# Rounding the operands of the block products one product at a time in a two-layer decoder step

### What is the reference?

```python
def rmsnorm(x, g):
    xf = x.astype(jnp.float32)
    y = xf * lax.rsqrt(jnp.mean(xf * xf, axis=-1, keepdims=True) + EPS)
    return (y * g.astype(jnp.float32)).astype(x.dtype)

def swiglu(x, w_gate, w_up, w_down):        # w_gate, w_up: 1024 x 2688
    return (jax.nn.silu(x @ w_gate) * (x @ w_up)) @ w_down

def decoder_layer(x, state, norm_gains, ...):
    g = norm_gains
    x = x + 0.5 * rmsnorm(swiglu(rmsnorm(x, g[0]), ffn1_w_gate, ffn1_w_up, ffn1_w_down), g[1])
    mix, new_state = token_mixer(rmsnorm(x, g[2]), state, ...)
    x = x + rmsnorm(mix, g[3])
    x = x + 0.5 * rmsnorm(swiglu(rmsnorm(x, g[4]), ffn2_w_gate, ffn2_w_up, ffn2_w_down), g[5])
    return x, new_state
```

### What does the change do?

The stage buffer grows from two chunks to all four, so that all chunks can be mixed before any operand is rounded. The rounding and the low parts then go by product (k), each over four chunks in one instruction, with a wait of TensorE for each product instead of each chunk. The orders of ScalarE, GpSimd and VectorE change accordingly.

```diff
-        stage = at("stage", [P, 2, 4, HT], F32, h_at + (EARLY_H + 6) * nbytes([P, T], F32))
+        stage = at("stage", [P, 14, HT], F32, h_at + (EARLY_H + 6) * nbytes([P, T], F32))
...
+        def x_whole(k):
+
+            return {A11: stage[:, 0:4, :], A12: stage[:, 4:8, :], A22: stage[:, 8:12, :], A11MINUS21: x_ops_f[:, 2, :, HT:T],
+                    A22MINUS21: x_ops_f[:, 3, :, HT:T], MIXED2: x[:, 0:4, HT:T], MIXED4: x[:, 4:8, HT:T]}[k]
+
+        def x_parts(k):
+
+            home = {A11: x_first[:], A12: x_ops[:, 0], A22: x_ops[:, 1], A11MINUS21: x_ops[:, 2], A22MINUS21: x_ops[:, 3],
+                    MIXED2: x_r[:, 0:4, :], MIXED4: x_r[:, 4:8, :]}[k]
+            return home[:, :, 0:HT], home[:, :, HT:T]
...
+        X_ORDER = (A11, A22MINUS21, MIXED2, A12, A11MINUS21, MIXED4, A22)
...
-                splits(n_up, n_up + 14)
+                splits(n_up, n_up + 16)
                 low(0)
                 low(1)
-                splits(n_up + 14, n_up + 17)
+                splits(n_up + 16, n_up + 18)
                 low(2)
-                splits(n_up + 17, n_up + 21)
+                splits(n_up + 18, n_up + 22)
                 low(3)
-                splits(n_up + 21, n_up + UP_PLAIN)
+                splits(n_up + 22, n_up + UP_PLAIN)
...
-                if before_chunk:
-                    before_chunk(c)
...
                     pe.wait_ge(w_low, PRODUCTS * done + k + 1)
+                    if w == 0:
+                        pe.wait_ge(x_op_ready, ops0 + k + 1)
...
-        def act_x_operands(act, l, which, c):
+        def act_x_operand(act, l, which, k):
 
             done = 2 * l + which
-            b = c % 2
-            act.wait_ge(x_normed, 8 * done + 2 * c + 2)
-            act.activation(x_first[:, c, 0:HT], stage[:, b, 0, :], ACT.Copy).then_inc(x_op_hi, 1)
-            act.activation(x_ops[:, 0:2, c, 0:HT], stage[:, b, 2:4, :], ACT.Copy).then_inc(x_op_hi, 1)
-            act.wait_ge(x_mixed, 12 * done + 3 * c + 1)
-            act.activation(x_ops[:, 2:4, c, 0:HT], x_ops_f[:, 2:4, c, HT:T], ACT.Copy).then_inc(x_op_hi, 1)
-            act.wait_ge(x_mixed, 12 * done + 3 * c + 3)
-            act.activation(x_r[:, c:DC:4, 0:HT], x[:, c:DC:4, half(1)], ACT.Copy).then_inc(x_op_hi, 1)
+            if k in (A11, A12, A22):
+                act.wait_ge(x_normed, 8 * done + (7 if k == A11 else 8))
+            else:
+                act.wait_ge(x_mixed, 12 * done + {A22MINUS21: 10, MIXED2: 12, A11MINUS21: 10, MIXED4: 12}[k])
+            act.activation(x_parts(k)[0], x_whole(k), ACT.Copy).then_inc(x_op_hi, 1)
...
             silu(0)
+            high(14)
             silu(1)
-            act_x_operands(act, l, which, 0)
+            high(15)
             h_high(0)
+            high(16)
+            silu(2)
             h_high(1)
-            high(14)
-            silu(2)
-            high(15)
-            act_x_operands(act, l, which, 1)
-            high(16)
+            high(17)
+            high(18)
             h_high(2)
-            high(17)
-            act_x_operands(act, l, which, 2)
-            high(18)
+            high(19)
+            act_x_operand(act, l, which, A11)
+            act_x_operand(act, l, which, A22MINUS21)
+            high(20)
+            act_x_operand(act, l, which, MIXED2)
             silu(3)
-            high(19)
-            high(20)
+            high(21)
+            high(22)
+            act_x_operand(act, l, which, A12)
             h_high(3)
-            high(21)
-            act_x_operands(act, l, which, 3)
-            high(22)
-            silu(4)
+            act_x_operand(act, l, which, A11MINUS21)
             high(23)
             high(24)
+            silu(4)
+            act_x_operand(act, l, which, MIXED4)
+            high(25)
+            act_x_operand(act, l, which, A22)
+            high(26)
             h_high(4)
-            high(25)
-            high(26)
-            silu(5)
             high(27)
             high(28)
+            silu(5)
...
-            def x_lows(c):
...
+            def x_low(k):
+                hi, lo = x_parts(k)
+                dve.wait_ge(x_op_hi, PRODUCTS * done0 + X_ORDER.index(k) + 1)
+                dve.tensor_tensor(lo, x_whole(k), hi.bitcast(F32), ALU.subtract).then_inc(x_op_ready, 1)
...
             x_mix(0)
             up(0)
             up(1)
-            x_lows(0)
             gate(2)
             x_mix(1)
+            x_mix(2)
             up(2)
-            x_lows(1)
-            x_mix(2)
+            x_mix(3)
             gate(3)
-            x_lows(2)
+            x_low(A11)
+            x_low(A22MINUS21)
+            x_low(MIXED2)
             up(3)
-            x_mix(3)
+            x_low(A12)
+            x_low(A11MINUS21)
             gate(4)
-            x_lows(3)
             w_mix(0, (0,))
-            up(4)
+            x_low(MIXED4)
             w_mix(0, (1,))
             w_lower(0, 0)
+            x_low(A22)
+            up(4)
             w_lower(0, 1)
             w_lower(0, 2)
             gate(5)
```

More of the change, by code:

```diff
@@ L1003, in pe_step, with pe_product @@
             return mm
-        def pe_product(pe, n, low, k, bank, first, before_chunk=None):
+        def pe_product(pe, n, low, k, bank, first):
             for c in range(4):
@@ L1126, in pe_ffn @@
                 pe_unit(pe, i % 3, n_up + 2 * i, (lambda c: c == 7 and pe_pre_sum(pe, v)) if i == OPEN else None)
-            ops0 = 28 * (2 * l + which)
+            ops0 = PRODUCTS * (2 * l + which)
             for w in range(PAIRS):
@@ L1132, in pe_ffn, with product @@
                 z, first_col, second_col = ZS[w % 2], FIRST_COLS[w % 2], SECOND_COLS[w % 2]
-                def product(k, bank, before_chunk=None):
+                def product(k, bank):
                     pe.wait_ge(w_low, PRODUCTS * done + k + 1)
-                    pe_product(pe, n + k, w_slot(w, k, after), k, bank, k in (A11, A22MINUS21, A12), before_chunk)
+                    if w == 0:
+                        pe.wait_ge(x_op_ready, ops0 + k + 1)
+                    pe_product(pe, n + k, w_slot(w, k, after), k, bank, k in (A11, A22MINUS21, A12))
                 if w == 0:
@@ L1146, in pe_ffn @@
                     pe.wait_ge(h_scaled, f0 + PLAIN_TILES + w - 1)
-                product(A11, z, (lambda c: pe.wait_ge(x_op_ready, ops0 + 7 * c + 7)) if w == 0 else None)
+                product(A11, z)
                 product(A22MINUS21, second_col)
@@ L2391, in x_mix @@
             def x_mix(c):
-                b = c % 2
+                low = 12 + c % 2
                 if which == 1 and c == 0:
@@ L2397, in x_mix @@
                     dve.wait_ge(cs_stored, 16 * HC * (l + 1))
-                for j in range(2):
-                    dve.scalar_tensor_tensor(stage[:, b, 2 * j:2 * j + 2, :], halves(x[:, c + 4 * j, :]), gain(l, 4 * which, c + 4 * j),
+                for j, out in enumerate((stage[:, c:low + 1:low - c, :], stage[:, 4 + c:9 + c:4, :])):
+                    dve.scalar_tensor_tensor(out, halves(x[:, c + 4 * j, :]), gain(l, 4 * which, c + 4 * j),
                                              pair(3), ALU.mult, ALU.mult).then_inc(x_normed, 1)
@@ L2401, in x_mix @@
                 dve.wait_ge(x_normed, 8 * done0 + 2 * c + 2)
-                dve.tensor_tensor(x_ops_f[:, 2:4, c, HT:T], stage[:, b, 0:4:3, :],
-                                  stage[:, b, 1:2, :].broadcast_to([P, 2, HT]), ALU.subtract).then_inc(x_mixed, 1)
+                dve.tensor_tensor(x_ops_f[:, 2:4, c, HT:T], stage[:, c:9 + c:8, :],
+                                  stage[:, low:low + 1, :].broadcast_to([P, 2, HT]), ALU.subtract).then_inc(x_mixed, 1)
                 dve.wait_ge(x_put[c // 2], 32 * (done0 + 1))
@@ L2405, in x_mix @@
                 dve.wait_ge(x_mixed, 12 * done0 + 3 * c + 1)
-                dve.scalar_tensor_tensor(x[:, c, half(1)], x_ops_f[:, 3, c, HT:T], -1.0, stage[:, b, 0, :],
+                dve.scalar_tensor_tensor(x[:, c, half(1)], x_ops_f[:, 3, c, HT:T], -1.0, stage[:, c, :],
                                          ALU.mult, ALU.subtract).then_inc(x_mixed, 1)
                 dve.wait_ge(x_mixed, 12 * done0 + 3 * c + 2)
-                dve.scalar_tensor_tensor(x[:, 4 + c, half(1)], x[:, c, half(1)], -1.0, stage[:, b, 2, :],
+                dve.scalar_tensor_tensor(x[:, 4 + c, half(1)], x[:, c, half(1)], -1.0, stage[:, 4 + c, :],
```

### What does the profiler show before the change?

The page is one execution under the profiler, slowest core; times in us unless marked ns, Lnnn a source line. Parts: engine busy times, 40 slices in busy tenths (PEclk is TensorE's granted clock), DMA queues, the critical chain, the costliest instruction groups (busy, mean ns, idle before and its releaser), DMA issues.

```text
span 2133.0 us, 45510 instructions
## 1 busy us (share of the span) xinstructions
PE 2096.6 (98%) x18864; PEld 2044.2 (96%) x18864; DVE 1343.7 (63%) x2147; ACT 1000.9 (47%) x2031; POOL 789.9 (37%) x645
## 2 busy tenths in 40 slices
PE   8999999999999999999999999999999999999999
PEld 8899999999889989999999999999998899999998
DVE  6999611666457899950189994036554678999313
ACT  5466522534344646652265664235143545566422
POOL 4411374533324431134443113544332354311442
PEclk9999999999999999999999999999999999999999
DMA  5333442322233423343242334333224134233432
GB/s 174 89 100 100 128 110 84 91 71 66 61 93 103 127 85 100 102 128 97 80 138 84 103 100 140 94 89 81 72 61 101 57 114 128 86 103 101 129 90 78
DMA packets 395245, 209.79 MB, mean 98 GB/s; under 512 B 31920, under 2 KB 385472, under 8 KB 395040
## 3 DMA queue, kind: packets, MB, share of 16 engines
q1 hardware_dynamic: 394896, 206.84, 34.3%
q10 hardware_dynamic: 144, 0.06, 0.0%
HBM read 189.18 MB, written 17.67 MB: 97 GB/s over the span
## 4 chain that ended last, share of the span: by engine, by line
PE 83%; DVE 12%; ACT 2%; issue 1%; DMA 1%; POOL 1%; SPq 0%; DVEq 0%; ACTq 0%
PE ps L1001 47%; PE ps L1013 28%; PE ps L1284 1%; DVE x_ops L2420 1%; DVE stage L2399 1%; DVE xn_lo L2222 1%; DVE x_ops L2417 1%; DVE x_ops_f L2402 1%; POOL w_lo L882 1%; DMA w_raw<-in_ffn_w_up 1%; DVE numer L2846 1%; DVE x_r L2422 1%; DVE x L2238 1%; DVE spare L2464 1%; DVE x_first L2415 1%
## 5 line engine op out<-in xcount | busy, mean ns | idle before, releaser
L882 POOL TENSOR_TENSOR w_lo<-w_raw,w_hi 128x512 fp32r<-128x512 f32 (+1 forms) x440 | 578.6, 1325 | 769.2 <-ACT w_hi L1626 767.7
L1001 PE MATMUL ps<-xn_hi,w_hi 128*128 128x272 f32 x2496 | 572.0, 296 | 17.8 <-POOL w_lo L882 13.3
L1001 PE MATMUL ps<-xn_hi,w_lo 128*128 128x272 f32 x2496 | 555.3, 289 | 0.0
L1001 PE MATMUL ps<-xn_lo,w_hi 128*128 128x272 f32 x2496 | 554.2, 289 | 0.0
L1626 ACT ACTIVATE w_hi<-w_raw 128x512 fp32r<-128x512 f32 (+1 forms) x440 | 264.6, 605 | 597.2 <-PE ps L1001 463.0
L1001 PEld LDWEIGHTS ps<-xn_hi,w_hi 128*128 128x128 f32 x2496 | 408.1, 190 | 40.1 <-issue 30.8
L1001 PEld LDWEIGHTS ps<-xn_lo,w_hi 128*128 128x128 f32 x2496 | 409.0, 190 | 0.3
L1001 PEld LDWEIGHTS ps<-xn_hi,w_lo 128*128 128x128 f32 x2496 | 407.1, 190 | 0.0
L1013 PE MATMUL ps<-x_ops,w_hi 128*128 128x272 f32 x1920 | 368.8, 289 | 0.3
L1013 PEld LDWEIGHTS ps<-x_ops,w_hi 128*128 128x128 f32 x1920 | 302.1, 189 | 1.6 <-ACT rstd L1863 1.1
L2204 DVE TENSOR_TENSOR acc<-acc,gs 128x544 f32<-128x544 f32 (+1 forms) x45 | 35.2, 781 | 319.9 <-ACT gs L1696 319.3
(11 more groups left out here) (402 smaller groups left out, 3512.2 us busy)
## 6 DMA issues: line engine op xcount, KB each, us to landing
w_raw<-in_ffn_w_down SPq DMA_DIRECT2D x160, 256.0 KB, 2.8
w_raw<-in_w_in SPq DMA_DIRECT2D x120, 256.0 KB, 2.9
w_raw<-in_ffn_w_gate SPq DMA_DIRECT2D x76, 256.0 KB, 2.9
spare_f<-in_ffn_w_gate SPq DMA_DIRECT2D x64, 256.0 KB, 2.8
spare_f<-in_ffn_w_up SPq DMA_DIRECT2D x64, 256.0 KB, 2.9
w_lo_f<-in_ffn_w_up SPq DMA_DIRECT2D x56, 256.0 KB, 2.9
w_raw<-in_ffn_w_up SPq DMA_DIRECT2D x48, 256.0 KB, 2.9
x_aside<-x SPq DMA_DIRECT2D x16, 544.0 KB, 4.5
```

Of the source, the lines that this page charges most:

```text
L882: pool.tensor_tensor(w_lo[:, q % RING, 0:m], w_raw[:, q % RAW, 0:m], w_hi[:, n % RING, 0:m].bitcast(F32), ALU.subtract).then_inc(w_split, 1)
L1001: mm = pe.matmul(pair(p)[:, a, :], w, z[:, half(a)], start=(k == 0 and j == 0), stop=(k == chunks - 1 and j == 2))
```

### How long did it take before?

| | before |
|---|---|
| median of the runs | 2137.16 us |
| profiled execution | 2134.72 us, span 2133.0 us |
| TensorE busy | 2096.6 us (98%), 18864 matmuls |
| VectorE busy | 1343.7 us (63%) |
| ScalarE busy | 1000.9 us (47%) |
| GpSimd busy | 789.9 us (37%) |
| mean granted clock | 0.996 |

### What did the forecast say?

TensorE, busy 98% of the span, was taken to bound the kernel, so only its waits could be had: 2137.2 - 13.3 (waits on w_lo) - 1 (waits at the products) = about 2123 us, range 2119 to 2131.

### Did it help?

The edit saved 1.1% of the run time.

The changed kernel takes 2114.65 us (median of four runs, 2114.0 to 2116.17) against 2137.81 us before (median of four runs, 2136.04 to 2139.61; the three runs known earlier gave 2137.16 us): 23.2 us less, a ratio of 0.9893 (95% interval 0.9876 to 0.991). It was forecast faster, at 2123 us with a range of 2119 to 2131 us, so the direction was right and the gain, 14 us in the forecast, too small.

What follows compares the result with a forecast made beforehand.

Steps and rivals of the forecast that it cites:

- That the pause would go: Feed-forward stages: TensorE's four waits on GpSimd's w_lo vanish, 2.57 us in the first stage, 13.3 us over the four.
- the sum: Whole kernel: 2137.2 us less 13.3 us of waits on w_lo and 1 us at the products, about 2123 us.
- The small waits at the products: TensorE's waits at the products, 2.2 us on ScalarE and 0.9 us on VectorE, shrink by about 1 us together.
- That VectorE would keep up: Before a stage's first product: VectorE saves 4 to 5 us, more than the 2.57 to 4.0 us asked of it.
- four meetings fewer in a part: VectorE's subtracts, 7 instead of 16, meet GpSimd's four times less in a stage, about 1 us lost at each meeting.
- The way to a slower kernel: Operand work after the fourth chunk's mixing ends 5 us after TensorE arrives: 20 us of new waits, 2144 us; slower 0.06.

### Why was the prediction right in its direction and too small in its size?

**Main cause of the outcome.** Before, each feed-forward part had TensorE stand still for 2.57 to 3.96 us (13.3 us in all) while ScalarE, next in line to round weights, waited for VectorE to mix the next chunk of x, and behind three of the four pauses its clock was at a mean of 0.50 to 0.68 over the next 5 us. The change removes that pause, and it makes VectorE ready early enough that the pause does not come back at the first block product. Both are needed: putting the weights ahead alone took 2132.0 us, since 9.4 us of waits on VectorE then stood at the first products, and the operands by product with the weights late (later than before, with 16.4 us of waits on them) took 2135.6 us. Weights ahead and all chunks mixed first, with the operands still made by chunk, took 2116.0 us against the changed kernel's 2114.65 us (22.0 and 23.2 us less than the kernel before run beside each). So two moves carry the gain, the weights ahead and the mixing of all chunks first. The rounding by product, which gave the change its form, adds 1.2 to 1.4 us by these numbers, less than the runs of one kernel differ.

**That the pause would go: right.** The 13.3 us on GpSimd's low weights are at zero in the trace after, and nothing took their place.

**The step that failed: the sum had no term for the clock.** It took the gain as 13.3 us of waits and 1 us at the products. But the granted clock fell to its lower level (1.2 of 2.4 GHz) at three of the four pauses, and in the 5 us behind them TensorE did 28, 28 and 22 matmuls instead of 42, worth 5.7 us. The trace of before had shown this. TensorE's busy time fell by 5.9 us for the same 18864 matmuls. That the two agree is in part chance: from the second feed-forward part on it fell by 8.4 us, of which 2.7 us stay open, and ahead of that it rose by 2.4 us, as the changed kernel's profiled run had a longer drop of the clock at its start than the kernel before and one in the first token mixer that the kernel before had not. Pauses of 3.67 us and more, put back into the changed kernel, brought the lower clock back in all eight cases. The Trainium skill, "TensorE: Matmul & The Clock Gate", section "What's actually happening", says that a clock gate passes only part of the array's clock pulses when TensorE has not been busy lately; the trace of before agrees, with 0.50 to 0.68 granted behind three of the pauses, and 1.00 behind the shortest, of 2.57 us.

**The small waits at the products: named, undersized.** They were 3.1 us and were expected to shrink by 1 us; 0.7 us are left, 2.4 us less. The three terms of the profiled pair are then 13.3 + 2.4 + 5.9 = 21.6 us against 20.3 us of span, and the rest lies outside these parts (TensorE's wait for the low part of x grew from 3.2 to 4.9 us). The medians differ by 23.2 us, 2.9 us more than the profiled pair. That may be the clock too, as 17 runs of the kernel before were granted 0.994 to 0.997 on average and four of the changed one 0.997 (the profiled one) to 1.000, but no trace shows where.

**That VectorE would keep up: right; the reason given: mostly wrong; its size: right by luck.** The forecast had it that 7 subtracts instead of 16 meet GpSimd less often, four meetings fewer in a part, which with 1 us less in fixed parts makes 4 to 5 us. With the seven cut into 14 the kernel took 2116.5 us, and with all 16 back, but behind the mixing, 2116.0 us. What counts most is where they stand. The same 16 instructions in a part took 84.9 us in all four in the kernel before and 56.5 us there, and the changed kernel's seven take 44.4 us. Of the 64 in the four parts 40 ran long before, each of them beside GpSimd, and 16 behind the mixing; in the changed kernel 12 of its 28 do.

So the meetings fell from ten to three in a part, most of it by the place, and the subtracts saved 10 us in a part. About half of this went elsewhere: VectorE's mixing, more of it now beside GpSimd's work, rose from 39.7 to 48.3 us. VectorE as a whole was busy 22.4 us less (1343.7 to 1321.3 us), 5.6 us in a part, and up to the first product of the first part 4.8 us less (50.2 to 45.4 us), near the estimate. The company of GpSimd was read from the timelines; no run moved GpSimd's work by itself. The Trainium skill, "SBUF — State Buffer", section "SBUF: two separate sides", says that a VectorE operation with two SBUF inputs and a GpSimd one that reads SBUF take a shared pair of ports in turn, each for a whole instruction; a subtract of 0.72 us alone and 1.8 us beside GpSimd in the trace of before agrees.

**The way to a slower kernel did not come about, but it was near.** VectorE was to be late by 5 us at the first product because the operand work starts only after the last mixing. In the changed kernel TensorE had no wait there, with up(4)'s product done 0.3 us before TensorE arrived in the first part. With the seven subtracts cut into 14 it had one, of 0.6 us, in that part.

### What carries over to other kernels?

Price a pause of TensorE as the wait plus what the clock does behind it, and read the granted clock and the matmuls in the few microseconds after each pause before summing. When a wait on one engine is taken away, ask whether the engine that is nearly late behind it (here VectorE, for which TensorE already waited 0.9 us at the first product of the first part) will give the time back: the weights ahead alone gave 5.2 of 23.2 us here, and with the mixing first as well 22.0 us. The subtracts took from 0.72 to 1.8 us by what GpSimd did beside them, so here their order was worth more than their count; look at what the order does to the engine's other work too.

### What did the runs show of the hardware that was not expected?

- Pauses of 2.41 to 2.42 us were followed by a mean clock of 0.66 over 5 us three times, while one of 2.57 us and one of 2.11 us were followed by 1.00. The pauses at 9 to 13 us of each run, ahead of the first part, went both ways too: 2.43 us (0.68) and 2.89 us (0.67) lowered the clock, and 2.79, 2.82, 2.94 and 3.13 us did not. All 12 pauses of 3.3 to 7.8 us inside the seven traces lowered it. The 4.9 to 5.2 us ahead of TensorE's very first work are another case: 1.00 was granted in the 5 us behind them in all seven.
- The clock also fell where TensorE had no pause. In four of the seven traces it went to its lower level for 3 to 4 us once, at the same place of the program in one of the two layers, within 2 us behind a row of narrow matmuls (4x4 and 4x1 in the timeline, 1.9 us in all): in the changed kernel from 533.5 to 537.0 us. In the other three traces it did not.
- In the kernel before, VectorE's operation on line 2399, which reads one input from PSUM, was stretched in none of its 32 instances, the one at 44.1 us beside GpSimd's work included, while the subtract on line 2420, with two inputs from SBUF, was stretched in all 16 (ns min/median/max):

```profile
L2399 DVE SCALAR_TENSOR_TENSOR stage<-x,par,ps x32: 764/772/776, 44.1 to 1819.2; 128x544 f32<-128x544 f32 x32
```

```profile
L2420 DVE TENSOR_TENSOR x_ops<-x_ops_f,x_ops x16: 1787/1806/1875, 53.2 to 1824.8; 128x544 fp32r<-128x544 f32 x16
```
